# The S5 input chunks of a hybrid diffusion layer stored as they lie in SBUF and transposed by their loads

**Trace summary.** The page is one execution under the profiler, slowest core; times in us unless marked ns, Lnnn a source line. Parts: engine busy times, 40 slices in busy tenths (PEclk is TensorE's granted clock), DMA queues, the critical chain, the costliest instruction groups (busy, mean ns, idle before and its releaser), DMA issues.

```text
span 1260.5 us, 20881 instructions; the slowest of 8 cores (1239.4 to 1260.5 us)
## 1 busy us (share of the span) xinstructions
PE 1030.4 (82%) x6666; PEld 525.8 (42%) x6666; DVE 763.6 (61%) x1580; ACT 505.2 (40%) x725; POOL 293.4 (23%) x308
## 2 busy tenths in 40 slices
PE   0397259096889997679998979969999799999996
PEld 0364244065434443344443445424444345444443
DVE  7897589913377889867777110557338842361167
ACT  3376478424342221278882101125215474430000
POOL 2487368701002410000006000002063200033000
PEclk9999669589899999799998978989999998999999
DMA  9895657899977688567543785499946516634524
GB/s 210 186 251 157 126 114 195 186 250 265 167 153 147 108 153 195 125 149 137 119 90 91 166 178 147 82 239 230 180 116 122 113 67 152 133 69 115 100 51 84
DMA packets 90731, 186.53 MB, mean 148 GB/s; under 512 B 48320, under 2 KB 54272, under 8 KB 82176
## 3 DMA queue, kind: packets, MB, share of 16 engines
q0 software_dynamic: 15936, 78.42, 37.0%
q1 hardware_dynamic: 58400, 92.94, 26.7%
q10 hardware_dynamic: 16288, 13.83, 3.4%
HBM read 219.29 MB, written 40.08 MB: 206 GB/s over the span
## 4 chain that ended last, share of the span: by engine, by line
PE 46%; DVE 22%; DMA 12%; issue 9%; ACT 4%; POOL 4%; DVEq 1%; SPq 1%; ACTq 0%; POOLq 0%
PE psum L859 22%; PE psum L1156 10%; PE psum L1145 5%; DVE T1S L1779 4%; DMA RS<-st 3%; DVE T1S L1776 3%; POOL W0R L749 2%; DMA vT<-v 2%; DVE RS L1783 2%; PE psum L853 2%; DVE T2S L1777 2%; DMA Cm<-cmat 2%; DMA s5wS<-u 2%; PE psum L953 2%; PE psum L944 2%
## 5 line engine op out<-in xcount | busy, mean ns | idle before, releaser
L859 PE MATMUL psum<-h2T,wring 128*128 128x512 bf16 x1024 | 224.2, 382 | 6.0 <-ACT h2T L1194 6.0
L1156 PE MATMUL psum<-wring,hid 128*128 128x512 bf16 x768 | 174.4, 390 | 7.0 <-ACT hid L1419 4.7
L859 PEld LDWEIGHTS psum<-h2T,wring 128*128 128x128 bf16 x1024 | 100.5, 98 | 128.9 <-issue 10.4
L1918 DVE TENSOR_TENSOR rl<-psum,gate 128x512 f32<-128x512 f32 x32 | 22.1, 691 | 159.7 <-PE psum L1156 147.0
L1156 PEld LDWEIGHTS psum<-wring,hid 128*128 128x128 bf16 x768 | 76.1, 100 | 102.4 <-issue 17.4
L1432 ACT ACTIVATE rl<-psum,bias 128x512 f32<-128x512 f32 x128 | 87.2, 683 | 68.7 <-PE psum L859 63.2
L714 POOL DMA_DIRECT2D wring<-w x32 | 17.1, 535 | 360.6 <-PE psum L859 235.6
L859 PE MATMUL psum<-hTP,wring 128*128 128x512 bf16 x384 | 88.3, 384 | 1.7 <-ACT ZS L1176 1.4
L1900 DVE TENSOR_TENSOR hid<-rl 128x512 bf16<-128x512 f32 x48 | 41.8, 882 | 58.9 <-ACT rl L1432 58.9
L1072 PE MATMUL psum<-vT,wring 128*128 128x512 bf16 x256 | 57.0, 386 | 12.4 <-DMA vT<-v 12.4
L1779 DVE TENSOR_TENSOR T1S<-T1S,T2S 128x128 f32<-128x128 f32 x128 | 58.2, 454 | 13.4
(11 more groups left out here) (231 smaller groups left out, 1968.1 us busy)
## 6 DMA issues: line engine op xcount, KB each, us to landing
wring<-w POOLq DMA_DIRECT2D x32, 1024.0 KB, 11.3
wring<-w_ada POOLq DMA_DIRECT2D x12, 1024.0 KB, 16.6
xsl<-xin SPq DMA_DIRECT2D x16, 512.0 KB, 10.5
xj<-xin SPq DMA_DIRECT2D x128, 64.0 KB, 2.4
x1s<-xj SPq DMA_DIRECT2D x16, 512.0 KB, 5.2
xf<-x1s SPq DMA_DIRECT2D x16, 512.0 KB, 10.6
yout<-xf SPq DMA_DIRECT2D x124, 64.0 KB, 15.7
wy<-WYb ACTq DMA_DIRECT2D x16, 256.0 KB, 3.7
```

The costliest lines, as they stand in the source:

```text
L859: t = e.matmul(b[:], lhsT=wv[:, k, cols], rhs=rhs[:, k, ts], start=(k == 0), stop=(k == nk - 1))
L1156: t = e.matmul(b[:], lhsT=hid[:, 8 * ks + k, tb * 128:(tb + 1) * 128], rhs=wv[:, k, :], start=(ks == 0 and k == 0), stop=(ks == 3 and k == 7))
```

**Old kernel.**

- time, median of 3 runs: 1261.2 us
- lowest and highest: 1259.01, 1282.9 us
- profiled execution: time: 1261.56 us
- profiled execution: span of the slowest core: 1260.5 us (others from 1239.4)
- granted TensorE clock, by core: 0.916 to 0.935
- TensorE, VectorE, ScalarE, GpSimd busy: 82%, 61%, 40%, 23%
- chain that ended last: PE 46%, DVE 22%, DMA 12%, issue 9%, ACT 4%, POOL 4%
- DMA packets: 90731, of these 48320 under 512 B
- DMA bytes: 186.53 MB, mean 148 GB/s

**Reference program.**

```python
def s5_direction(u, s0, lam_re, lam_im, log_dt, b_re, b_im, c_re, c_im, d, reverse):
    uf = u.astype(f32).reshape(bsz, n, N_S5_GROUPS, S5_GROUP)      # 64 groups of 16 channels
    lam_bar = jnp.exp(lam * dt)
    b_bar = ((lam_bar - 1.0) / lam)[:, :, None] * b_mat
    bu = jnp.einsum('blgh,gph->blgp', uf.astype(jnp.complex64), b_bar)
    ...
    _, s = lax.associative_scan(_combine, (a, bu), reverse=reverse, axis=1)
    y = jnp.einsum('blgp,ghp->blgh', s, c_mat).real + d * uf
    return y.reshape(bsz, n, D_S5), s[:, last]

def token_mixer(h, s0_f, s0_b, grid_w, lp):
    z = h @ lp['w_in'] + lp['b_in']
    u_a = z[..., :D_S5]
    y_f, sf = s5_direction(u_a, s0_f, ..., reverse=False)
    y_b, sb = s5_direction(u_a, s0_b, ..., reverse=True)
    v = jax.nn.gelu(y_f + y_b)
    v = v * jax.nn.sigmoid(v @ lp['w_glu'] + lp['b_glu'])
    ...
```

**Patch.** The partition order of a chunk row goes from (position, channel), 16 j + h, to (channel, position), 8 h + j. A block uaT is stored by one transfer as it lies in SBUF, in rows of 2 KB, in place of 8 transfers with rows of 256 B. The four kinds of load of dr.u read it with the new helper chunk_rows, in pieces of 256 B, where they read rows of 2 KB. WZ and the two product buffers, and the target partitions of the W0R gather, take the new order; the waits on the stores' semaphores are counted anew.

```diff
-    WZ = [mp.put("WZ%d" % i, [128, 2, 8, 8, 16], BF16, at(24 + 4 * i)) for i in range(2)]
+    WZ = [mp.put("WZ%d" % i, [128, 2, 8, 16, 8], BF16, at(24 + 4 * i)) for i in range(2)]
-    X1 = mp.put("X1", [128, 8, 8, 16], F32, at(48))
+    X1 = mp.put("X1", [128, 8, 16, 8], F32, at(48))
-    X2 = psum[:, 3072:4096].rearrange("p (g i h) -> p g i h", g=8, i=8)
+    X2 = psum[:, 3072:4096].rearrange("p (g h i) -> p g h i", g=8, i=8)
...
+    def chunk_rows(ap):
+
+        return ap.rearrange("(g h) j n -> (h j) g n", h=16)
...
         def store_u(hf, ct):
             e.wait_ge(*free_at("ua", hf, 2 * ct + 1))
-            v = dr.u[hf, ct].rearrange("(j h) g n -> g h j n", h=16)
             n = 8 * hf + ct
-            for gl in range(8):
-                ld(v[gl], uaT[n % 3][16 * gl:16 * gl + 16], u_out[n % 3])
+            ld(dr.u[hf, ct], uaT[n % 3][:], u_out[n % 3])
 
         def load_uz(gb):
...
-            ld(Uz[gb % 3][:], dr.u[0, gb], uz_in[gb % 3])
+            ld(Uz[gb % 3][:], chunk_rows(dr.u[0, gb]), uz_in[gb % 3])
...
-            ld(sw[:, 2], dr.u[hf, gb], s)
+            ld(sw[:, 2], chunk_rows(dr.u[hf, gb]), s)
...
-            ld(s5w[0][gb % 4][:, 2], dr.u[1, gb], s5w_in[gb % 4])
+            ld(s5w[0][gb % 4][:, 2], chunk_rows(dr.u[1, gb]), s5w_in[gb % 4])
...
-                e.dma_start(out=W0R[16 * i:16 * i + 16, 8 * blk:8 * blk + 8, :].rearrange("p (s g) c -> p s g c", s=2),
+                e.dma_start(out=W0R[i::8, 8 * blk:8 * blk + 8, :].rearrange("p (s g) c -> p s g c", s=2),
                             in_=k[:, :, :, (7 - i) * 16:(7 - i) * 16 + 128]).then_inc(w0_in, 16)
...
-                    t = e.transpose(b[:, gl * 128:(gl + 1) * 128], WZ[blk % 2][:, ri, gl].rearrange("p i h -> p (i h)"), identb[:])
+                    t = e.transpose(b[:, gl * 128:(gl + 1) * 128], WZ[blk % 2][:, ri, gl].rearrange("p h i -> p (h i)"), identb[:])
...
-            br_, bi_ = [Bb[:, i, gs, :].unsqueeze(2).broadcast_to(shp) for i in range(2)]
-            pzr, pzi = [t[:, gs, :].unsqueeze(3).broadcast_to(shp) for t in pZ]
+            br_, bi_ = [Bb[:, i, gs, :].unsqueeze(3).broadcast_to(shp) for i in range(2)]
+            pzr, pzi = [t[:, gs, :].unsqueeze(2).broadcast_to(shp) for t in pZ]
```

More of the change, by code:

```diff
@@ L516, in load_uz @@
                 e.wait_ge(*full_at("Z", 0, 4 * (gb - 3) + 3))
-            e.wait_ge(u_out[gb % 3], 128 * (gb // 3 + 1))
-            ld(Uz[gb % 3][:], dr.u[0, gb], uz_in[gb % 3])
+            e.wait_ge(u_out[gb % 3], 16 * (gb // 3 + 1))
+            ld(Uz[gb % 3][:], chunk_rows(dr.u[0, gb]), uz_in[gb % 3])
         def load_y(hf, gb):
@@ L582, in sp @@
         for i in range(3):
-            e.wait_ge(u_out[i], (768, 640, 640)[i])
+            e.wait_ge(u_out[i], (96, 80, 80)[i])
         e.wait_ge(g_step, 64)
@@ L1206, in ua @@
             if n >= 3:
-                e.wait_ge(u_out[n % 3], 128 * (n // 3))
+                e.wait_ge(u_out[n % 3], 16 * (n // 3))
             for th in range(2):
@@ L1638, in dve @@
         cib = CIp.unsqueeze(2).broadcast_to([128, 64, 16])
-        tb1 = WZ[0][:].rearrange("p a g i h -> p (a g i h)").bitcast(F32).rearrange("p (g h) -> p g h", h=16)
-        tb2 = X2.rearrange("p g i h -> p (g i) h")
+        tb1 = WZ[0][:].rearrange("p a g h i -> p (a g h i)").bitcast(F32).rearrange("p (g h) -> p g h", h=16)
+        tb2 = psum[:, 3072:4096].rearrange("p (g h) -> p g h", h=16)
         e.wait_ge(bmat_in, 16)
@@ L1651, in wz_products @@
             gs = slice(8 * blk, 8 * blk + 8)
-            shp = [128, 8, 8, 16]
-            br_, bi_ = [Bb[:, i, gs, :].unsqueeze(2).broadcast_to(shp) for i in range(2)]
-            pzr, pzi = [t[:, gs, :].unsqueeze(3).broadcast_to(shp) for t in pZ]
+            shp = [128, 8, 16, 8]
+            br_, bi_ = [Bb[:, i, gs, :].unsqueeze(3).broadcast_to(shp) for i in range(2)]
+            pzr, pzi = [t[:, gs, :].unsqueeze(2).broadcast_to(shp) for t in pZ]
             tt(X1[:], br_, pzr, ALU.mult)
```

**Outcome.** The edit cost 0.72% of the run time.

The changed kernel takes 1269.62 us (median of seven runs, 1264.68 to 1276.82) against 1260.89 us before (seven runs, 1257.32 to 1283.55): ratio 1.0072, 95% interval 1.0046 to 1.0097, so it is slower by about 0.7%, 8.7 us between the medians (10.6 us if 1282.9 and 1283.55 us of the kernel before are left out, median 1259.01). The span of the profiled execution went from 1260.5 to 1266.4 us.

The account below looks back on a forecast made before the run. The prediction took DMA traffic around the first half's Y stage to bound the kernel. It summed 1261 + 12 (delayed initial state) + 7 (second-half loads) - 6 (gather) + 0 (VectorE products) = 1274 us, range 1246 to 1300.

Parts of the forecast that it names:

- Where it bounds: First half's Y stage: DMA traffic bounds; all 16 engines busy from 252 to 300 us, nearly so until 340 us.
- The price of a load: Each load in 256 B pieces: from 0.9 us of all engines to at most 2.7 us, 1.8 us more.
- net of about 14,300: Stores lose 896 short packets per block, 16 blocks; 32 loads gain 896 each: about 14,300 more packets.
- 12 us in the first half: About 12 loads between 252 and 303 us put 21 us more ahead of the initial state; 12 counted.
- 6 us at the gather: Stores before 231 us become one issue each, first loads leave earlier, gather's last landing shortens by about 6 us.
- 7 us in the second half: Single-buffered block loads that end TensorE waits: 1.8 us more on 8 loads, about half exposed, 7 us.
- 0 for the VectorE products: VectorE products change only their index order: 0 us.
- The other side: Short reads cost little more; freed SP queue brings Y and initial state forward: about 12 us less, 1249 us.

**Why the prediction came near the time, and which of its steps were wrong.**

The prediction was 1274 us; 1269.6 us was measured against 1260.9 before, a ratio of 1.0072 (1.0046 to 1.0097). The direction and the place of the bound were right. That the time came so near is in part luck: its terms were +12 and -6 us for the first half and +7 us for the second, and the traces show, on the median core, about 0 for the first half in all and 2 to 3 us for the second. Part of the rest of the measured loss is in the spread between the cores, for which the prediction had no term.

In what follows, Z are the products that turn the loaded S5 input into chunk states and Y those that turn states and input into output; in the first part of the layer TensorE makes Y of the first half and then Z of the second half, whose last product and the initial state loaded from DRAM both have to be there before VectorE starts the second half's scan. Marks are medians over the eight cores of one trace.

**The main cause.** The loads of the S5 input in pieces of 256 B make the kernel slower. Put alone into the kernel before they gave 1269.2 and 1275.2 us where that kernel gave 1257.9 to 1260.9 on the same chip; taken out of the changed kernel they gave 1256.0 us (one time, from another set of executions). In the first half they are slow because they run beside weight loads on the GpSimd queue and the two queues move packets one for one, as if served in turn on each DMA engine. In the middle of TensorE's long wait (316 to 320 us) the SP queue moved 150 packets and 0.04 MB, the GpSimd queue 149 packets and 0.68 MB of weights. Before, with rows of 2 to 4 KB on the SP queue, 185 against 182 packets moved 0.55 MB against 0.67 MB. The slowest 1024 short packets in a row, one load's worth, took 19.4 to 22.1 us on each core, with 625 to 687 of the weights in between. In the second half, where the loss that is left on the median core arises, this is not what happens: 63 of the 64 loads there had their packets through in 1.3 to 2.6 us, with at most 15 of the weights in between. What makes those loads late is not shown beyond their own 0.3 us more.

**Where it bounds: right.** The prediction put the bound at the DMA traffic around the first half's Y stage, which feeds the last Z products and the second scan. TensorE's longest wait for an input block there grew from 5.3 to 16.6 us on the slowest cores. Which of the two things fed there would come last was another matter, told below.

**The price of a load: wrong in its mechanism.** The prediction charged each load 1.8 us more of all 16 engines, from an upper bound of 42 ns for a 256 B packet and 118 ns for one of 2 KB. The packet records of the two traces say otherwise (duration in ns, mean and median):

```
                             before (core 1)   changed (core 7)
SP queue, 256 B              19.6, 18          18.9, 18
SP queue, 2 KB               117.7, 84         109.7, 84
GpSimd queue, 4 KB           385.6, 322        378.0, 322
GpSimd queue, 8 KB           770.2, 627        778.0, 628
```

A load takes 1024 * 18.9 / 16 = 1.2 us of all engines instead of 128 * 117.7 / 16 = 0.9 us: 0.3 us more, not 1.8. The share of the SP queue even fell, from 26.7% to 25.5%, with 12,544 more packets. (That is the prediction's net of about 14,300 less 1,792 packets of 4 B: 16 fewer for each of the 112 store transfers that are gone.) The Trainium skill, page "DMA: Bandwidth & Descriptors", section "Why small descriptors are slow (HBM only)", gives a fixed overhead of about 3 cycles per packet, on 8 cycles of data at 256 B. An estimate from that page for 2 KB is 8 * 11 = 88 cycles in short pieces against 64 + 3 = 67 in one, 31% more; the means here, 8 * 18.9 = 151 ns against 117.7 ns, are 28% apart, close to it, but the medians, 144 against 84 ns, are 71% apart.

What the price left out is what stands between the packets. Such a load is 1024 / 16 = 64 packets per engine, and with a weight packet of 322 to 628 ns between any two, an estimate from the medians above is 21 to 40 us; the slowest 1024 took 19.4 to 22.1 us per core, and the load that TensorE waited longest for landed 26.7 us after its issue. That the weights beside it cause most of this was shown by holding back five weight loads until the last Z product: the stretch from the first Y to the last Z product, 71.8 us before and 83.7 us after the change, became 61.0 and 64.6 us. The short pieces cost 11.9 us beside the weights and 3.6 us without them.

**12 us in the first half: the size came true by luck, on another path, and not to the end.** The prediction let the loads delay the initial state. The initial state landed earlier than before, at 332.3 us instead of 334.8. What grew by 11.9 us is the stretch from the first Y to the last Z product, by waits that the prediction had no price for. It began 5 us earlier, so the last Z product came 6.9 us later than before, and the scan of the second half started no later (338.1 and 337.6 us). Before, VectorE had waited for the initial state, 3.4 us ahead of the scan's start on nearly every core; now the last Z product is what it waits for, 7.6 to 7.8 us ahead of it on every core. With the short loads and the old stores the scan started at 345.4 us, with the new store and long loads at 333.1 us. So on the scan's start the store gains 5 us and the loads, beside the new store, cost 4.5, and the first half comes out even.

**6 us at the gather: right within 1 us.** TensorE began Y at 246.2 us instead of 251.2. The time from the issue of the last gather transfer to the first Y product fell from 9.2 to 5.8 us, and that issue came 2.1 us earlier. The one store per block did this: with it alone in the kernel before, Y began at 245.7 us, with the gather unchanged, so nothing of it is left for the new target partitions.

**7 us in the second half: too large by the waits.** TensorE's waits for the single-buffered blocks rose from a median of 8.5 us per core to 11.3, by 2.8 us and not 7. With only these eight loads back in 2 KB rows they fell to 7.7 us, and the kernel took 1264.1 and 1259.1 us while the long wait of the first half stayed. From the scan's start to the last product the changed kernel takes 2.5 us more than before (909.8 against 907.3), about what these waits add; eight loads at 0.3 us more of all engines are 2.4 us, an estimate that fits as well and needs no turns. By the two times the eight loads would be worth 8 us, but these are from another set of executions and 5 us apart.

**0 for the VectorE products: right.** A VectorE product of the Z weights took 1222 to 1224 ns before and 1222 to 1223 ns after.

**The other side.** The prediction's strongest way to a faster kernel was that short reads cost little more than long ones. They do cost little in engine time, and the earlier Y and the earlier initial state both came, and the kernel is still slower: the conclusion failed on the wait beside the weights, which made the last Z product the later of the two.

**What stays open.** At the last product of all, the medians of the cores' marks account for 2 us and the slowest cores' spans for 5.9 us (1260.5 to 1266.4), of 8.7 us between the medians of the times. The time is that of the slowest core, and the cores lie further apart after the change: in its seven executions the slowest stood 7.7 to 16.1 us above the median core, in four of the kernel before (the profiled one and the three of 1257.9 to 1260.9 us) 4.5 to 7.2 us. So part of the loss is spread between cores. What makes the spread isn't shown: the wait of the second half was longest (14.2 us) on the core that ended last, which fits but doesn't prove it, and with only the new store in the kernel before the distance in one execution was 11.7 us.

**What to carry to other kernels.**

When a transpose can ride on the store or on the load, count how often each is done (here once against twice) and ask which of them runs beside another queue's large packets: there the side with short pieces gets its packets' share and not its bytes' share. Price a transfer of short pieces as its packets per engine times the duration of the packet that stands between them, as long as the other queue has work (in the second half the short packets went in 1.3 to 2.6 us per load with hardly a weight packet among them), and look at the packets and bytes of both queues in a window of a few us. Moving the competing traffic can be worth more than the layout: holding five weight loads until the last Z product made the changed kernel 1247.0 us and the kernel before 1244.4 and 1246.4 us, where without the hold they took 1269.6 and 1260.9 us, in another set of executions.

**What the runs showed of the hardware.**

- A 256 B packet occupied a DMA engine for 18 ns at the median and a 2 KB packet for 84 ns. A DMA share near 1 doesn't tell which queue is starved: from 314 to 322 us it was 0.99 while TensorE waited for a load, and from 316 to 320 us the queue of that load had 6.7% of the engines' time.
- Two queues with work moved packets one for one while the weights kept the engines full: 150 to 149, 198 to 197 and 156 to 159 in windows of 4 us, in the first with 256 B on one side and about 4.6 KB on the other, 0.68 MB / 149. 1024 short packets took 1.3 to 2.6 us with at most 15 weight packets among them and 19.4 to 22.1 us with 625 to 687.
- While the short loads were served slowly, SP's own issue instructions took 3.6 to 8.2 us each instead of 0.3 to 1.0 us, so that work behind them was issued late too: the initial state at 319.0 us instead of 302.8. With the weights held back issues of up to 3.6 us were left.
- Rows of 2 to 4 KB lose to the other queue too: with the weights held, the last Z product of the kernel before came 10.9 us earlier.
